# The order of two weight streams ahead of attention: ada units first, then w_qkv in rounds

**Trace summary.** One profiled execution on the slowest core, in us unless ns is written; L12 is line 12 of the kernel. 1 busy time (PEld: TensorE's weight loads), 2 busy tenths in 40 slices (PEclk: granted clock), 3 DMA queues, 4 the chain that ended last, 5 costly groups with the idle time before them and its releaser, 6 DMA issues.

```text
span 714.4 us, 7243 instructions; the slowest of 8 cores (710.8 to 714.4 us)
## 1 busy us (share of the span) xinstructions
PE 585.9 (82%) x2520; PEld 461.5 (65%) x2520; DVE 571.8 (80%) x565; ACT 346.2 (48%) x476; POOL 37.5 (5%) x33
## 2 busy tenths in 40 slices
PE   3689999797776649676665897998989898998997
PEld 3588878676555437454455685776767676776775
DVE  1786887977869999878879886887777788778776
ACT  3013140244453223333316675775757676775774
POOL 0030112040121000000000000000000000000000
PEclk9999877789898856988965999999989999999999
DMA  8999999999999999999999999999999999999993
GB/s 254 342 347 342 333 336 343 339 345 338 340 339 346 336 320 347 343 347 340 337 340 344 343 347 332 341 343 346 345 328 340 345 342 345 333 343 346 344 325 117
DMA packets 33263, 237.55 MB, mean 333 GB/s; under 512 B 3878, under 2 KB 3910, under 8 KB 4684
## 3 DMA queue, kind: packets, MB, share of 16 engines
q1 hardware_dynamic: 32976, 235.48, 96.4%
q10 hardware_dynamic: 252, 1.61, 0.9%
HBM read 236.56 MB, written 0.52 MB: 332 GB/s over the span
## 4 chain that ended last, share of the span: by engine, by line
DMA 52%; DVE 16%; PE 13%; issue 9%; ACT 5%; POOL 3%; DVEq 0%; SPq 0%; ACTq 0%; POOLq 0%
DMA raw<-in_w 30%; DMA raw<-in_ada 9%; DMA raw<-in_qkv 8%; DVE acc L789 7%; DMA raw<-in_wo 6%; DVE w_lo L747 5%; ACT w_hi L564 4%; PE ps L391 3%; PE ps L419 3%; PE ps L397 3%; PE ps L392 3%; POOL xt L1001 3%; PE ps L461 1%; DVE acc L774 1%; ACT relu L705 1%
## 5 line engine op out<-in xcount | busy, mean ns | idle before, releaser
L747 DVE TENSOR_TENSOR w_lo<-raw,w_hi 128x1024 fp32r<-128x1024 f32 x272 | 320.6, 1221 | 102.2 <-ACT w_hi L564 98.7
L564 ACT CAST w_hi<-raw 128x1024 fp32r<-128x1024 f32 x272 | 271.2, 1047 | 257.4 <-DMA raw<-in_qkv 111.6
L391 PE MATMUL ps<-w_hi,act_hi 128*128 128x512 f32 x448 | 194.7, 435 | 56.3 <-ACT w_hi L564 51.0
L789 DVE SCALAR_TENSOR_TENSOR acc<-raw,cond,acc 128x1024 f32<-128x1024 f32 x154 | 189.7, 1280 | 10.2 <-DMA raw<-in_ada 8.6
L392 PE MATMUL ps<-w_hi,act_lo 128*128 128x512 f32 x448 | 189.9, 424 | 0.0
L397 PE MATMUL ps<-w_lo,act_hi 128*128 128x512 f32 x448 | 153.6, 433 | 1.5 <-DVE w_lo L747 1.2
L391 PEld LDWEIGHTS ps<-w_hi,act_hi 128*128 128x128 f32 x448 | 94.2, 210 | 89.2 <-issue 62.8
L397 PEld LDWEIGHTS ps<-w_lo,act_hi 128*128 128x128 f32 x448 | 89.9, 208 | 35.2 <-DVE w_lo L747 17.1
L392 PEld LDWEIGHTS ps<-w_hi,act_lo 128*128 128x128 f32 x448 | 93.8, 209 | 19.7
L391 PE MATMUL ps<-w_hi,hid_hi 128*128 128x512 f32 x128 | 51.9, 406 | 1.1 <-ACT w_hi L564 1.0
L419 PEld LDWEIGHTS ps<-ones,acc 128*128 128x128 f32 x240 | 39.2, 256 | 18.3 <-DVE acc L794 8.0
(11 more groups left out here) (94 smaller groups left out, 270.9 us busy)
## 6 DMA issues: line engine op xcount, KB each, us to landing
raw<-in_w SPq DMA_DIRECT2D x94, 1024.0 KB, 15.0
raw<-in_ada SPq DMA_DIRECT2D x88, 1024.0 KB, 14.7
raw<-in_qkv SPq DMA_DIRECT2D x24, 1024.0 KB, 14.8
raw<-in_wo SPq DMA_DIRECT2D x16, 1024.0 KB, 14.6
raw<-in_w SPq DMA_DIRECT2D x4, 512.0 KB, 11.6
xt<-in_xt ACTq DMA_DIRECT2D x1, 1536.0 KB, 10.6
out_y<-y SPq DMA_DIRECT2D x2, 256.0 KB, 2.0
cols<-in_cols SPq DMA_DIRECT2D x1, 61.5 KB, 7.2
```

Source lines behind the costliest of these rows:

```text
L391: pe.matmul(ps[:, bank, :], hi[:, k, :], w_hi[:, at_hi + k - a, :], start=first and k == 0, stop=False)
L564: act.copy(flat(w_hi[:, place(p, HI_CHUNKS), :]), raw_piece(p)).then_inc(hi_ok, 1)
L747: dve.tensor_tensor(flat(w_lo[:, place(p, LO_CHUNKS), :]), raw_piece(p), flat(w_hi[:, place(p, HI_CHUNKS), :]).bitcast(F32), ALU.subtract) ...
L789: ins = dve.scalar_tensor_tensor(dst, src[:, e, :], c, dst, ALU.mult, ALU.add)
```

**Old kernel.**

| | before |
|---|---|
| median of 3 runs | 722.48 us (721.17 to 722.75) |
| profiled execution, its own time | 716.21 us |
| its span on the slowest core | 714.4 us (all cores: 710.8 to 714.4) |
| busy share PE / DVE / ACT / POOL | 82% / 80% / 48% / 5% |
| moved by DMA | 237.55 MB, mean 333 GB/s |
| chain that ended last | DMA 52%, DVE 16%, PE 13%, issue 9%, ACT 5% |
| mean granted TensorE clock, by core | 0.858 to 0.892 |

**Task.**

```python
mod = silu(c) @ ada_w + ada_b                    # (2048) @ (2048, 6*2048)
sh1, sc1, g1, sh2, sc2, g2 = split(mod, 6)
h = rmsnorm(x, ln1_g) * (1 + sc1) + sh1
q, k, v = split(h @ w_qkv, [2048, 2560])         # 16 query heads, 4 key and 4 value heads of 128
o = swa_sink_mixer(q, k, v)                      # chunks of 64 in a band of 128, sinks, T5 bias
x = x + g1 * (o @ w_o)
h = rmsnorm(x, ln2_g) * (1 + sc2) + sh2
x = x + g2 * (square(relu(h @ mlp_w1)) @ mlp_w2)
```

**Change tried.** The stream begins with the 32 ada units of groups 0 to 3. Four rounds follow, one for each feature quarter, of four w_qkv units (key, value and two query blocks) and two ada units of group 4. Then come the other two query blocks. The number of units is the same, and from the unit behind the query blocks on the order is the same; Q_AT goes from 52 to 56. ScalarE and VectorE take their steps of the first norm in places that fit the new order.

```diff
@@ plan
-    s = ada(0)
-    for g in (1, 2):
-        a, w = ada(g), start(g - 1)
-        s += a[:3] + [w[0], a[3], w[1], a[4], w[2], a[5], w[3]] + a[6:]
-    a, w = ada(3), start(2)
-    s += a[:3] + [w[0]] + a[3:5] + [w[1]] + a[5:] + w[2:]
+    s = [u for g in range(A_G1) for u in ada(g)]
     a = [u for g in range(A_G1, A_G2) for u in ada(g)]
-    queries = [("qkv", cb, kq) for cb in range(QB + 2, QKV_BLOCKS) for kq in range(KQ)]
-    for w in start(3) + queries[:KQ]:
-        s += [w, a.pop(0)]
-    s += queries[KQ:] + [a.pop(0) for _ in range(2 * AU)]
+    for kq in range(KQ):
+        w = start(kq)
+        s += [w[0], a.pop(0), w[1], a.pop(0)] + w[2:]
+    s += [("qkv", cb, kq) for cb in range(QB + 2, QKV_BLOCKS) for kq in range(KQ)] + [a.pop(0) for _ in range(2 * AU)]
@@ scalar engine
             for q in range(KQ):
-                upto(AT["qkv", KB, q] + 1)
                 high_part(q)
                 for r in BIAS_AT[q]:
                     take_bias(r)
-                upto(AT["qkv", START[-1], q] + 1)
+            upto(AT["qkv", START[-1], KQ - 1] + 1)
@@ vector engine
             for q in range(KQ):
-                upto(ADA_END[q] + (3 if q < KQ - 1 else 2))
+                upto(ADA_END[q] + (3 if q < KQ - 1 else 1))
                 take_cols(q)
-                upto(AT["qkv", KB, q] + 1)
-                low_norm(q)
+                if q:
+                    low_norm(q - 1)
+            upto(AT["qkv", KB, 0] + 1)
+            low_norm(KQ - 1)
```

**Estimate beforehand.** The prediction took the kernel to be bound by the weight stream where the change acts. To 722.5 us it added 2 us for the seam and 3 us for lag and wait, giving 727.5 us, range 720.5 to 737.

**Effect.** New time over old: 1.0168, so slower.

The changed kernel took 733.04 us (median of 6 runs, 729.58 to 738.6) against 721.95 us (median of 6, 717.8 to 725.97): a ratio of 1.0168, 95% interval 1.0128 to 1.0207. It is slower by 11.1 us. The range held it, and the loss is over twice the forecast 5 us. The cores of this chip differ within one execution: in five of the six, some took 717 to 724 us and others 727 to 735.

A forecast was written before the change was run, and what follows sets the result against it.

The forecast's parts named there:

- The range: Whole kernel: forecast time between 720.5 and 737 us, likeliest 727.5 us.
- the forecast 5 us: Whole kernel: 2 us of dry stream after the ada units plus 3 us around attention, on 722.5 us.
- The bound: Where the change acts, the weight stream limits, DMA engines 98 to 100% busy; bytes stay, only small dips can be saved.
- The seam: Between last ada unit and first w_qkv unit: no release for some 15 us, stream dry for about 2 us.
- That work still fits: Start units: a round of 72 matmuls takes TensorE 16.4 us against 18.5 us of stream.
- It regains 2 us per round: Start units: TensorE, starting some 14 us late and cold, catches up 2 us each round; part of the lag reaches attention.
- The late sum: Attention slots move four units later, so ada group 6 waits about 4 us for the sum of group 4.
- lag and wait together: Around attention: TensorE's remaining lag and ada group 6's wait for group 4's sum cost 3 us of lost stream.
- The way to the other side: Ring swallows the seam, TensorE keeps its clock, attention's dips go: 720.5 us; chance of faster by over 0.2%: 0.15.

**Why the prediction was right in its direction and too small by over half.**

The main cause: the weight stream, whose DMA engines were 98 to 100% busy before, ran dry in the new order because ring slots came free too late: at the seam between the ada units and the w_qkv units, at the sum of ada group 4, which comes four units later, and, on the cores where TensorE ran at a granted clock of 0.81, where ScalarE waits for the transposed keys. From 120 to 320 us the profiled execution moved 309.8 GB/s instead of 340.1, which is 17.8 us of stream. The other 4.5 us of the 22.4 us between the two profiled executions are not the stream's: behind the last ada unit, where both orders are the same, TensorE ran at a granted clock of 0.81 and its core needed 90.7 us instead of 86.2.

The same changed kernel took 11.1 us more (ratio 1.0168) on the chip of the result, the first chip, and 6.7 us more (1.0075) on another, which granted 1.00 in the rounds. Two things differ. In the first chip's profiled execution six of eight cores ran the rounds at 0.81; they issued the last ada unit at 643 to 647 us, the two that kept 1.00 at 634 and 637 us, and all eight cores of the other chip at 636 to 638 us. And six cores, not the same ones, ran the last stage at 0.81, which took 90 to 92 us on them and 84 to 87 us on every other core of every profile kept. The first part is the new order's, as it makes TensorE's pace count. The second is in a stage that the change leaves as it was; whether the new order brought the lower clock there is not shown. How the two share the 4.4 us between the medians stays open.

- The bound, that nothing could be won since the bytes stay, was right: no order that was run was faster. What was lost up to 320 us is idle time of the stream.
- The seam, the stretch between the last ada unit and the first w_qkv unit, was sized well. The prediction had no ring slot released for some 15 us after the last ada unit and the stream dry for 2 us; it was 14.6 us, and 3.4 us of stream on the slowest core (1.4 to 3.4 by core). Two parts erred in opposite directions: the 32 small matmuls of the sum took 7.0 us instead of 4.1, after 11.6 us in which TensorE was idle, and GpSimd 2.8 us instead of 6.1. With the seam spread out, so that VectorE and ScalarE took w_qkv units during that chain, the dip was gone and the kernel took 723.0 us against 719.9 (1.0052). That interval (1.0035 to 1.0069) overlaps with that of the changed kernel on another chip (1.0049 to 1.0101), so what the seam alone is worth in time isn't settled.
- The step that failed is "That work still fits", with its "It regains 2 us per round": that a round of four w_qkv units and two ada units costs TensorE less time than it costs the stream, so that a lag is made up. It took the full-clock distance of 0.23 us between matmuls for a stretch in which TensorE never rests. On six of the first chip's eight cores it was 0.26 us: 72 matmuls take 18.9 us against 18.5 us of stream, and nothing is regained. In the same execution the two cores that kept 1.00 had no dip at 200 to 220 us (DMA share 1.00), the other six had one (0.73 to 0.81). On another chip, about the same pace, made by extra products at full clock, brought the dip back and cost 8.9 us in the new order, and nothing in the old one (ratio 0.9993, 0.9971 to 1.0015); the last ada unit was then issued at 645 to 648 us, as late as on the six slow cores. The clock itself couldn't be set. At full clock a lag is not what costs: with TensorE's work on the start units cut by a third and nothing else, the loss stayed (1.0111).
- The Trainium skill (TensorE: Matmul & The Clock Gate, Seeing it yourself) states that dense matmuls on three or more cores of a die bring a peak-current limit of 13/16 of the clock, 1.95 GHz, on the whole die. The trace agrees in the value, 0.81 and 0.26 us, but not in the scope: cores 0 and 1 stayed at 1.00 in the rounds beside cores 2 and 3 of their die. And on another chip, with the extra products, all eight cores were busy for the same 60 of 60 us at 1.00.
- A step was missing: where the attention's first steps fall. With the slots four units later, their work meets the late sum. With the slots back at their old places it stands among query units that now come back to back, where the old order had ada units between them. There ScalarE waits for a transpose and casts nothing, and VectorE has no ada unit to release. With the seam spread out, the slots back and TensorE's work on the start units cut by a third the kernel was still at 1.0085, with VectorE idle for 4.8 and 7.0 us there and four units released in 23.5 us. With the old order restored from the 44th unit on, slots included, in addition to the spread seam and the lighter work, it was at 1.000 (0.9989 to 1.0010). So ada units first cost nothing in that setting; what was lost is the alternation behind them. The waits alone are not the loss, as the kernel before has them too (2.4 and 4.7 us) and its stream does not dip. Whether restoring the alternation is enough without the lighter TensorE work wasn't tried; the lighter work lowered the loss in neither kernel in which it was tried, though with and without it ran on different chips (1.0111 against 1.0075 with no other edit, 1.0085 against 1.0060 with the seam spread and the slots back).
- The late sum was foreseen, but not its size: VectorE waited 7.0 us for the sum of group 4, against about 4 forecast, and from 240 to 300 us the stream lost 6.6 us, against 3 counted for lag and wait together; with the 4.4 us lost where ScalarE waits for the transposed keys, that term measured 11 us. At full clock on the other chip the wait was still 6.1 us. Slots back at their old places, and nothing else changed, did not mend it (1.0095): the wait moved to the query units.
- The way to the other side, a TensorE that keeps its clock and an attention with fuller ring, did not come. On six cores of the first chip the clock did not hold. On the other chip it held at 1.00 on all cores, and the kernel still lost 6.7 us.
- That these 6.7 us lie near the 5 us of the sum is in part luck: the sum did not have the second way in which the attention slots cost, and it had the lag made up, which six cores of the first chip did not do.

**What to carry to other kernels.**

In a kernel bound by its stream, units that need no TensorE are the filler between those that do: count at each place of the order what can be released while an engine waits there, not only whether each engine's total work fits. Price work that is packed without pauses also at the slower pace that a chip may grant, here 15% more time per matmul than read from a stretch with pauses. Before a difference between two executions is put down to a change, find a landmark that both have late in the stream and compare the cores on both sides of it: here 17.9 us had come up by the last ada unit and 4.5 us came behind it, where nothing was changed. When an edit that removes a wait leaves the time as it was, look for the same wait one step further on: it was so twice here.

**What the runs showed of the hardware.**

- A third level of TensorE's granted clock, between 1.2 and 2.4 GHz: 0.81, with 512-column matmuls 0.26 us apart against 0.23 (1.00) and 0.43 (0.50, from 211.5 to 214 us). From 140 to 200 us it came on six of eight cores of one chip; on another, in the run with the extra products, all eight cores were busy for the same 60 us at 1.00.
- The same level at the end of the kernel, on six cores: the last stage took them 90.3 to 92.0 us, and 83.9 to 84.8 us the two beside them at 0.97 to 1.00.
- GpSimd's four tensor_scalar of 128x192 took 2.8 us with VectorE idle for all but the first 1.0 us, and 7.1 to 9.8 us beside VectorE's multiply-adds of two SBUF tensors in the same execution. The Trainium skill (SBUF — State Buffer, Terms) has the two engines share one pair of SBUF ports that one holds for a whole instruction while the other is blocked; the trace agrees in direction.
